# A sigmoid four weight units later in ScalarE's order, at the start of a feed-forward stage

### What is the reference?

```python
# first block, 256 rows, D_MODEL 2048, D_FF 8192
f = jnp.square(jax.nn.relu(rms_norm(h, norm_mlp_pre[i]) @ mlp_w1[i])) @ mlp_w2[i]
h = h + rms_norm(f, norm_mlp_post[i])
...
# second block, context branch (256 rows, 512 channels)
def _conformer_conv(a, b, w_dw, b_dw, ln_g, ln_b, w_pw2):
    u = a * jax.nn.sigmoid(b)
    y = lax.conv_general_dilated(u, ...) + b_dw
    y = jax.nn.silu(_layernorm(y, ln_g, ln_b))
    return y @ w_pw2
```

### Which lines change?

The generator of ScalarE's context work takes its first step, the sigmoid and its wait for the load of `cu`, at step 4 and no longer at step 0. The loop over the remaining steps starts at 5; none of the steps 0 to 4 has work of its own.

```diff
             def context():
 
-                yield 0
+                yield 4
                 act.wait_ge(ev("e_in"), E_IN["u"])
                 A(cb[:, :, :], cb[:, :, :], ACT.Sigmoid).then_inc(ev("e_sqrt"), 1)
-                for n in range(128):
+                for n in range(5, 128):
                     yield n
                     if n == 6:
                         act.wait_ge(ev("e_T"), 1)
```

### Where does the old version spend its time?

One profiled execution on the slowest core, in us unless ns is written; L12 is line 12 of the kernel. 1 busy time (PEld: TensorE's weight loads), 2 busy tenths in 40 slices (PEclk: granted clock), 3 DMA queues, 4 the chain that ended last, 5 costly groups with the idle time before them and its releaser, 6 DMA issues.

```text
span 2905.1 us, 32293 instructions
## 1 busy us (share of the span) xinstructions
PE 2795.1 (96%) x13403; PEld 2188.4 (75%) x13403; DVE 1680.8 (58%) x1906; ACT 1237.5 (43%) x1493; POOL 316.7 (11%) x260
## 2 busy tenths in 40 slices
PE   4999899999979999999999999999999999999998
PEld 3777788888857777777777787887778788777776
DVE  3545455655545556555444564558885654678754
ACT  3444224544443333333343443444555444444543
POOL 1000100000013000000000020024200011312001
PEclk9999799999989999999999999999999999999999
DMA  6877466446577776676777666565444655553453
GB/s 217 282 252 265 153 210 207 152 145 244 189 245 255 277 243 233 234 248 219 270 250 240 231 212 218 202 231 166 153 134 170 206 185 196 169 168 131 163 172 129
DMA packets 292353, 600.29 MB, mean 207 GB/s; under 512 B 12482, under 2 KB 19210, under 8 KB 290032
## 3 DMA queue, kind: packets, MB, share of 16 engines
q1 hardware_dynamic: 278272, 545.69, 55.6%
q0 software_dynamic: 10960, 49.10, 4.7%
q10 hardware_dynamic: 2976, 3.45, 0.4%
HBM read 585.02 MB, written 13.17 MB: 206 GB/s over the span
## 4 chain that ended last, share of the span: by engine, by line
PE 61%; DVE 7%; ACT 2%; DMA 1%; issue 1%; POOL 0%; ACTq 0%; POOLq 0%; DVEq 0%
PE ps L639 17%; PE ps L641 17%; PE ps L640 17%; DVE wlo L1793 3%; PE ps L650 2%; DVE bvx L2314 2%; ACT whi L1229 1%; PE ps L1043 1%; PE ps L1061 1%; DVE ex L2294 0%; PE ps L1130 0%; PE ps L1154 0%; PE ps L621 0%; PE ps L863 0%; DMA h_d<-h 0%
## 5 line engine op out<-in xcount | busy, mean ns | idle before, releaser
L1793 DVE TENSOR_TENSOR wlo<-raw,whi 128x2048 fp32r<-128x2048 f32 x420 | 973.9, 2319 | 996.2 <-ACT whi L1229 995.4
L1229 ACT ACTIVATE whi<-raw 128x2048 fp32r<-128x2048 f32 x420 | 797.4, 1899 | 1376.6 <-PE ps L641 1165.6
L639 PE MATMUL ps<-whi,ay_hi 128*128 128x512 f32 x1728 | 689.9, 399 | 12.3 <-DVE wlo L1793 8.1
L639 PE MATMUL ps<-whi,ax_hi 128*128 128x512 f32 (+1 forms) x1632 | 652.6, 400 | 25.0 <-DVE wlo L1793 22.7
L641 PE MATMUL ps<-whi,ay_lo 128*128 128x512 f32 x1728 | 675.0, 391 | 0.0
L640 PE MATMUL ps<-wlo,ay_hi 128*128 128x512 f32 x1728 | 674.4, 390 | 0.0
L641 PE MATMUL ps<-whi,ax_lo 128*128 128x512 f32 (+1 forms) x1632 | 637.0, 390 | 0.0
L640 PE MATMUL ps<-wlo,ax_hi 128*128 128x512 f32 (+1 forms) x1632 | 636.1, 390 | 0.0
L639 PEld LDWEIGHTS ps<-whi,ax_hi 128*128 128x128 f32 x1632 | 310.8, 190 | 134.1 <-issue 59.2
L639 PEld LDWEIGHTS ps<-whi,ay_hi 128*128 128x128 f32 x1728 | 325.4, 188 | 94.3 <-issue 14.5
L641 PEld LDWEIGHTS ps<-whi,ay_lo 128*128 128x128 f32 x1728 | 325.1, 188 | 69.4
(11 more groups left out here) (475 smaller groups left out, 1998.1 us busy)
## 6 DMA issues: line engine op xcount, KB each, us to landing
raw<-in_w_in_dram SPq DMA_DIRECT2D x208, 1024.0 KB, 5.1
raw<-in_mlp_w_dram SPq DMA_DIRECT2D x128, 1024.0 KB, 6.4
raw<-in_w_mod_dram SPq DMA_DIRECT2D x96, 1024.0 KB, 7.4
raw<-in_w_out_dram SPq DMA_DIRECT2D x64, 1024.0 KB, 5.1
raw<-in_ple_gate_dram SPq DMA_DIRECT2D x16, 1024.0 KB, 5.1
z2c<-zsc POOLq DMA_DIRECT2D x13, 512.0 KB, 3.3
h<-in_x_dram POOLq DMA_DIRECT2D x2, 2048.0 KB, 10.7
G<-bias_d ACTq DMA_DIRECT2D x4, 768.0 KB, 6.3
```

What stands on the lines that cost most here:

```text
L639: mm(dst, hi_[:, kk, tt], whi[:, x.s % 2, k, 0:w], start=(nth == 0), stop=False)
L1229: A(whi[:, x.s % 2, :, 0:w], raw[:, x.slot, :, 0:w], ACT.Copy).then_inc(hi_ready, 1)
L1793: V.tensor_tensor(wlo[:, x.s % 2, :, 0:w], raw[:, x.slot, :, 0:w], f32v(whi[:, x.s % 2, :, 0:w]), ALU.subtract).then_inc(lo_ready, 1)
```

### What were the times without the change?

| | before |
|---|---|
| median of three runs (lowest to highest) | 2902.8 us (2900.07 to 2904.63) |
| profiled execution's own time | 2906.91 us |
| span of the profile | 2905.1 us |
| TensorE busy | 2795.1 us, 96% |
| VectorE / ScalarE / GpSimd busy | 1680.8 / 1237.5 / 316.7 us |
| slices of 72.6 us in which TensorE is busy less than 90% (of 40) | 2 (the first, at 40%, and the twelfth, at 70%) |
| one unit on TensorE at full clock (unit 2, 825.28 to 831.02 us) | 5.7 us |
| copy to `whi`, mean | 1.90 us |
| remainder `wlo`, mean | 2.32 us |
| squaring of a feed-forward tile on GpSimd (two tiles a chunk, 853.35 and 856.09 us) | 1.04 us each |
| load of feed-forward unit 3 issued / unit 5 issued | 818.75 / 847.31 us |
| units 3, 4, 6 start on TensorE | 847.43, 856.15, 870.28 us |

### What was predicted before the run?

The prediction took TensorE, 96% busy, to bound the kernel. It summed 16 us from the hole and 2 from the clock, less 4 for late loads and squares, to 14 us gained: 2889 us, range 2885 to 2895.

### Faster or slower?

Run time stayed within half a per cent, down by 0.28%.

| | before | after |
|---|---|---|
| median (lowest to highest), 20 runs each | 2904.73 us (2900.07 to 2910.91) | 2894.66 us (2889.47 to 2904.75) |
| ratio, 95% interval | | 0.9972 (0.9963 to 0.9980) |
| profiled execution's own time / span | 2906.91 / 2905.1 us | 2889.47 / 2887.7 us |
| TensorE busy | 2795.1 us | 2787.7 us |

What follows compares the result with a forecast made beforehand.

Steps and rivals of the forecast that it cites:

- TensorE is the limit and the hole comes from the sigmoid's wait for cu: Ahead of unit 3: TensorE, 96% busy, waits 16.4 us because ScalarE's sigmoid stands 20.59 us waiting for cu.
- Unit 3's weights land about 828 and its remainder is ready near 831 or 832, 15 to 16 us gained: Start of unit 3: its load, issued at 818.75, lands by about 828; copied without waiting for cu, 15 to 16 us gained.
- The clock gives 2 us more, 18 in all: Unit 3, behind the hole: without the clock's fall, ten matmuls no longer take 0.43 instead of 0.23 us; 2 us gained.
- Units 5 and 6 may come 1 to 3 us late; with the squares 4 us in all: Units 5 and 6: full queues delay their loads 1 to 3 us; overlapping with GpSimd's later squares, 4 us given back.
- The squares on GpSimd come about 1 us late at the turn: After unit 4: GpSimd's squares take about 9 us from its end, while TensorE wants them some 8 us after it.
- Behind unit 6 the gain stays to the end: Behind unit 6: TensorE is the limit again, so the 14 us gain stays to the end.
- The strongest way to no gain: Units 3 to 6: loads set them, sigmoid holds squares, hole moves to unit 6; time 2902; within 0.2% given 0.04.

### Why the prediction had the direction and the first hole, and was too high in the gain

The change made the kernel faster, 8.1 us by the ratio (0.9972, 0.9963 to 0.9980), where 14 were forecast. The time, 2894.66 us, lies just inside the range of 2885 to 2895, but that is no proof of the sum: three of its terms were off, two of them widely.

The main cause of the gain: ScalarE no longer stands 20.6 us in a wait for a load (`cu`) that the weight units don't need, so TensorE's hole of 16.4 us ahead of unit 3 closed to 1.5 us. More than half was given back, because the weights of the next units, loaded over full DMA engines beside the 2 MB store of h, came late. From ScalarE's copy of unit 2, the last thing ahead of the change, to TensorE's turn of the squared outputs ahead of unit 6 it took 51.65 us before and 44.32 after: 7.3 us. With the store cut to 128 KB the changed kernel took 37.23 us over the same way. Below, "the way" is this one, in one profiled execution of each kernel.

- *TensorE is the limit and the hole comes from the sigmoid's wait for cu.* Right. With the sigmoid left in its old place but waiting only for earlier loads than cu, the kernel took 2893.95 us for 2902.64, and the way 41.97 us. The place in the order made unit 3 1.6 us later than in the changed kernel, but unit 4 waited for its weights all the same; the hole came from the wait for cu.
- *Unit 3's weights land about 828 and its remainder is ready near 831 or 832, 15 to 16 us gained.* Right within 1 us: they landed 9.3 us after issue, and unit 3 started 14.69 us after the copy of unit 2 (832.5 on the time axis of before), 14.95 us sooner. The sum took 16.
- *The clock gives 2 us more, 18 in all.* This term failed: it was gained and then lost again. Unit 3 ran at full clock (5.62 us for 7.72), but behind the new hole unit 4 ran at a granted clock of 0.65 and took 8.39 us for 5.67. So the two units together lost 0.6 us where 2 were to be gained. In unit 4 the matmuls at half clock stood 0.43 us apart, those at full clock 0.23. The Trainium skill, "TensorE: Matmul & The Clock Gate", section "Wait — 56ns, not 53.3ns?", gives 426.7 ns from start to start for 512 columns at 1.2 GHz. The trace agrees with that at half clock.
- *Units 5 and 6 may come 1 to 3 us late; with the squares 4 us in all.* This is the step that failed most: its size, and the unit. Unit 4 was the late one, and it cost 5.6 us, with the squares 7.0. It was issued at the same distance as before (7.62 us from the copy of unit 2) and took 15.0 us to land, so TensorE waited 5.5 us for it. The prediction set the store of h beside the load of unit 5. But the store was still under way for 9 us of unit 4's load and for 2 us of unit 5's. With the store cut, unit 4's load took 10.6 us and the wait was 1.1. The number could be read before: the load of unit 4 took 13.8 us in the old kernel too (825.41 to 839.2), hidden there under the wait for cu. With the copy and the remainder, some 4.3 us, that puts unit 4 at 843.5 at best, 25.7 us from the copy of unit 2; it was 26.9. The Trainium skill, "DMA: Bandwidth & Descriptors", section "SWDGE vs HWDGE vs iDMA", says that the transfers of GpSimd and those of SyncE feed different queues of each DMA engine, which takes turns between them. The trace agrees: in 5.5 us of unit 4's load the two queues moved 145 and 141 packets, but 2.00 and 0.29 MB, since GpSimd's packets, mostly those of the store, were 13.8 KB in the mean and SyncE's 2.1. Whether a store in smaller packets would leave unit 4 on time wasn't tried.
- *The squares on GpSimd come about 1 us late at the turn.* Right: the turn came 1.4 us later, and with the sigmoid behind the copy of unit 4 that delay was gone (the way took 42.01 us, of which some 1 us less is unit 4 at a better clock).
- *Behind unit 6 the gain stays to the end.* As far as the traces tell, yes: from the turn to TensorE's turn at 1311.77 us it took 442.33 us before and 442.27 (to 1298.69) after. Behind that the two profiled executions part by 4.4 us more. 1.6 us of it fall between 1450 and 1500 us, at a granted clock of 0.97 before and 1.00 after; the rest lies behind 2265 us, and its cause wasn't looked for.

The sum, with what was measured: 14.95 + 2.10 - 5.58 - 2.72 - 1.42 = 7.33 us, where the prediction had 16 + 2 - 4 = 14. Of the 6.7 us between them, 1.05 are the hole, 2.6 the clock and 3.0 the late weights and squares. The strongest way to no gain, that the loads decide and the hole only moves, came in part: the loads and the slow clock behind them took back 8.3 of the 17.05 us won at unit 3, and at unit 4, not 6.

### What carries over to other kernels?

When a wait is taken off an engine, look up for each of the next few units when its own input landed in the old trace, one transfer at a time; a median over the stage (6.6 us for the eleven feed-forward units issued from 800 to 900 us of the kernel before) hides the one of 13.8 us that sets the new hole. A hole that is left can bring the slow clock again, as the 5.5 us ahead of unit 4 did, so count that term per hole left, not per hole closed. And ask first which of its waits an instruction needs: narrowing the wait so that it leaves out cu, without moving anything, gave as much as moving the sigmoid, as far as the totals tell (0.9961 for 0.9972, with intervals that overlap).

### What did the runs show that was not expected?

Executions of one kernel differ by up to 15 us (2889.47 to 2904.75 after), and the granted clock goes with it, if not strictly: of the 20 runs after, those at a mean clock of 0.993 took 2889.5 and 2889.7 us, those at 0.988 took 2904.2 and 2904.8, those at 0.987 took 2901.3 and 2902.5. In the two profiled executions, part of the difference lies in a stage that the change doesn't touch, some 500 us ahead of it. There the stretches of before and then of after read:

```profile
300.00:320.00 20.00, 20.00 (x110) 14.57 (x108) 3.26 (x8) 1.27 (x4) 0.00 (x0) 0.64 0.66 212
320.00:340.00 20.00, 12.60 (x62) 11.31 (x59) 13.18 (x22) 9.18 (x10) 6.21 (x7) 0.59 0.66 228
```

```profile
300.00:320.00 20.00, 20.00 (x139) 15.84 (x137) 5.79 (x11) 4.94 (x6) 0.00 (x0) 0.81 0.86 285
320.00:340.00 20.00, 12.21 (x54) 9.83 (x55) 12.73 (x23) 7.41 (x11) 12.06 (x11) 0.68 0.45 156
```

TensorE was busy in all of 300 to 320 in both, yet the clock was 0.64 in the one and 0.81 in the other. The turns of x at the end of this stage began at 332.88 us before and at 325.68 after, so the 5.7 us head start of the profiled execution after, the same at 408.86 (403.17 after) as at the copy of unit 2, comes from here. What decides when the clock falls there wasn't tried.

The same short wait can cost the clock or not. Before (at 1466.21) and after (at 1453.14) have a wait of 2.07 us ahead of a modulation product, and the stretch around it was at 0.97 before and at 1.00 after. The wait of before and that of after, then the two stretches:

```profile
1466.21 1.92 PE L650 MATMUL ps<-raw,cvec 128*32 128x512 f32 x8 [2.07 <-issue]
...
1453.14 1.07 PE L650 MATMUL ps<-raw,cvec 128*32 128x512 f32 x8 [2.07 <-issue]
```

```profile
1450.00:1500.00 50.00, 47.93 (x218) 34.40 (x217) 25.90 (x31) 23.58 (x21) 1.29 (x2) 0.97 0.76 264
```

```profile
1450.00:1500.00 50.00, 47.93 (x227) 34.22 (x226) 23.14 (x29) 20.10 (x16) 1.29 (x2) 1.00 0.73 252
```

That is 1.6 us between two turns of TensorE (227.80 us from 1311.77 to 1539.57 before, 226.20 us from 1298.69 to 1524.89 after).
